# Ordering TensorE's work in a two-layer block: projection halves and evictions moved ahead of exponentials, and products whose result nobody reads placed ahead of waits

## The chip, the cores and the metric

The kernel runs on one core of a Trainium2 chip. The metric is the device time in microseconds from launch to end, the median of several executions. The core has a matrix engine (TensorE; PE in the rows, with its weight loads as PEld), VectorE (DVE), ScalarE (ACT), GpSimd (POOL), and SyncE (SP), which here issues DMAs. The engines run their own instruction streams and meet at counting semaphores.

## What is computed

A decoder block with three kinds of token mixing side by side, twice, with fp32 data; 1024 tokens, a model width of 1024.

```python
for layer in range(2):
    h = _rms_norm(x, attn_norm[layer])
    (d_q, d_k, d_v, m_cq, m_ckv, m_krope, r_q, r_k, r_v, r_g) = _split_cols(h @ w_in[layer])
    o_diff = _diff_attention(d_q, d_k, d_v, ...)      # 4 heads, (softmax(q1 k1) - lam * softmax(q2 k2)) @ v, RMS norm
    o_mla = _mla(m_cq, m_ckv, m_krope, ...)           # 4 heads, q and k/v from normed latents, 64 + 32 columns
    o_ret = _retention(r_q, r_k, r_v, r_g, ...)       # 4 heads, chunks of 128, decayed state, silu gate
    x = x + jnp.concatenate([o_diff, o_mla, o_ret], axis=-1) @ w_out[layer]
    h = _rms_norm(x, ffn_norm[layer])
    x = x + (silu(h @ w_gate[layer]) * (h @ w_up[layer])) @ w_down[layer]
return _rms_norm(x, final_norm)
```

Both attentions are causal, and rotary embeddings are applied to their queries and keys and to those of the retention.

## The kernel before, in words

**Precision.** Every large product is three products of rounded operands: high x high, high x low, low x high. ScalarE rounds an operand to its high part, VectorE or GpSimd subtracts it for the low part. So each thing that TensorE makes and later multiplies goes through an eviction, a high part and a low part first.

**Stages of a layer** (one loop over the two layers in every engine): norm and transposes of the rows; projection with w_in, differential attention and MLA in one overlapped run; retention; w_out; norm; the feed-forward block, whose gate and up products are arranged as seven products of half sizes (as in Strassen's scheme, in the order 1, 2, 6, 7, 5, 4, 3) so that sums of halves are needed as operands; down projection.

**Units and steps.** Differential attention runs over units a = head x 8 + i, a tile of 128 queries each, long tiles first; `T` is 8. `DIFF_STEPS` runs from -8, because step a also projects unit a + 8 (queries, keys and values of the next head) in two halves, `diff_project(a + T, 0)` and `(…, 1)` (L791), with three rounded products for each of four blocks of the contraction, twelve for a half. The half goes to one bank, `Z_BANK`, which ScalarE evicts and frees (`z_free`). Step a of the main loop (L885 on) issues on TensorE: the scores of unit a (`diff_scores`, L805, which wait at its start for the exponentials of the units before, `s_exp`), the first projection half, the transposes of the probabilities of unit a - 1 (`diff_probs`; L836; they wait for VectorE's combination of the two softmaxes, `p_ready`, L1783), the second half, transposes of a new query-key pair, the output of unit a - 1. Where a is a multiple of 8 a new head's keys are read and the scores stand at the end of the step. The MLA units (32 as well, `MLA_STEPS` of 35) run in the same way: scores, transposes of probabilities, half of a retention projection (`ret_project`), output of unit a - 2, back transposition of the output of a - 3 (`mla_back`, L961), and transposes of a next query-key pair (`mla_transpose`, L916 and L917). The retention projections have 16 units n, at steps a = 7 to 14 (n = 0 to 7) and 21 to 28 (n = 8 to 15), table `ret_unit_at`.

**Other engines in the same steps.** ScalarE: in the MLA steps the high part of the probabilities, the exponential of unit a (L1322), then the eviction of the projection of the step into `r_z` (L1481), which frees `Z_BANK`. VectorE: the negated row maxima (`negated_max`, L1765), the combination, the low parts of the probabilities (`low_probs`, L1790), the output of a unit (`mla_take`, L1802), rotary products for the retention (`ret_rotate`). GpSimd: the sum of the rotary products, the scaled MLA output `m_mx` (L2366), the low parts of the feed-forward weights (L2448). SyncE's queue carries the DMAs; the mixed output makes a round trip through device memory (`mixed_scratch`).

**Products that nobody reads** exist already: `keep_clock(n)` (L979 to L983) issues n products of the 128 x 128 identity with a 512 column operand into `Z_BANK` at the last MLA steps and in the retention stage; the next real product overwrites the bank.

## Time and profile before

| what | value |
|---|---|
| median of 3 executions | 2674.77 us (2673.97 to 2679.45) |
| profiled execution | 2675.09 us, span 2673.3 us |
| mean granted TensorE clock in it | 0.983 |
| PE busy | 2536.8 us, 95% of the span, 13020 instructions |
| PE weight loads (PEld) | 2174.8 us, beside PE |
| VectorE (DVE) | 1534.9 us, 57% |
| ScalarE (ACT) | 1094.8 us, 41% |
| GpSimd (POOL) | 1013.3 us, 38% |
| DMA | 242.68 MB, mean 91 GB/s |

The 40 slices of the span show PE at 9 tenths in all but a few: 5 in the first, 8 in one in the middle, 7 in the last; the granted clock rounds down to 9 tenths everywhere but the last slice. Busy time alone says which engine bounds the kernel, and not what a move brings: for that the waits of this engine, the granted clock and what lies around each wait are read. In a row of a windows view stand the stretch, its length, the busy time (and instructions) of PE, PEld, DVE, ACT and POOL, the granted clock as a share of 2.4 GHz, the DMA share and GB/s.

### The profile page before, as it was taken

How to read it: one execution, taken by the hardware profiler on the slowest of the kernel's cores; microseconds unless marked ns; L12 is line 12 of the kernel's file. 1: busy time of each engine (PE TensorE's matmuls, PEld its weight loads, DVE VectorE, ACT ScalarE, POOL GpSimd, SP SyncE). 2: the span in 40 equal slices, each digit the busy share in tenths (PEclk: the TensorE clock that was granted, in tenths of full speed). 3: DMA queues.
4: the chain of work that ended last, by engine and by line, in shares of the span. 5: the costliest groups of instructions: out<-in, count | busy, mean ns of one | idle time of the engine just before them, and what ended most of it. 6: DMA issues, size and time to landing. Idle time of an engine off the chain costs nothing. (4 is left out here: it accounts for less than half of the span.)

```text
span 2673.3 us, 42984 instructions
## 1 busy us (share of the span) xinstructions
PE 2536.8 (95%) x13020; PEld 2174.8 (81%) x13020; DVE 1534.9 (57%) x3045; ACT 1094.8 (41%) x2503; POOL 1013.3 (38%) x1161
## 2 busy tenths in 40 slices
PE   5999989999899999999989999999998999999997
PEld 5999967878688888888879998777786888888886
DVE  4666555382655454577656765454727455445785
ACT  4444544272522222344444455433625222223444
POOL 2455432174254544301034555221823444441012
PEclk9999999999999999999999999999999999999998
DMA  5111011023233333473331101011232333236533
GB/s 180 29 34 35 20 37 38 5 89 142 71 107 96 97 114 106 175 268 97 103 110 31 37 19 41 5 38 46 81 124 65 113 108 111 83 109 244 207 97 122
DMA packets 238651, 242.68 MB, mean 91 GB/s; under 512 B 27904, under 2 KB 171008, under 8 KB 238464
## 3 DMA queue, kind: packets, MB, share of 16 engines
q1 hardware_dynamic: 238464, 240.43, 27.9%
q8 instruction: 88, 1.44, 0.2%
q14 instruction: 99, 0.81, 0.1%
HBM read 172.75 MB, written 67.63 MB: 90 GB/s over the span
## 5 line engine op out<-in xcount | busy, mean ns | idle before, releaser
L2448 POOL TENSOR_TENSOR fw_a_lo<-fw_a_raw,fw_a_hi 128x512 fp32r<-128x512 f32 x132 | 180.0, 1365 | 458.9 <-DVE fw_s_raw L2031 458.9
L2448 POOL TENSOR_TENSOR fw_s_lo<-fw_s_raw,fw_s_hi 128x512 fp32r<-128x512 f32 x176 | 229.9, 1320 | 52.7 <-ACT fw_s_hi L1521 52.7
L733 PE MATMUL banks<-ht_hi,da_hi 128*128 128x512 f32 x496 | 192.9, 389 | 0.0
L733 PE MATMUL banks<-ht_lo,da_hi 128*128 128x512 f32 x496 | 192.9, 389 | 0.0
L733 PE MATMUL banks<-ht_hi,da_lo 128*128 128x512 f32 x496 | 192.9, 389 | 0.0
L733 PE MATMUL banks<-w_diff_hi,ht_hi 128*128 128x384 f32 x512 | 180.8, 353 | 6.3 <-DVE ht_lo L1708 4.3
L733 PE MATMUL banks<-w_diff_hi,ht_lo 128*128 128x384 f32 x512 | 172.6, 337 | 0.0
L733 PE MATMUL banks<-w_diff_lo,ht_hi 128*128 128x384 f32 x512 | 172.4, 337 | 0.0
L2276 POOL TENSOR_TENSOR qk_rot<-rope_a,rope_b 128x512 f32<-128x512 f32 x64 | 82.6, 1291 | 210.1 <-DVE rope_b L1737 210.1
L1765 DVE TENSOR_REDUCE stats<-banks 128x1 f32<-128x1024 f32 (+3 forms) x192 | 138.5, 748 | 31.5 <-PE banks L934 26.7
L733 PE MATMUL banks<-h_t_hi,fw_s_hi 128*128 128x512 f32 x352 | 139.4, 396 | 11.2 <-DVE h_t_lo L2035 8.2
L1595 ACT ACTIVATE u_two<-u_two 128x512 f32<-128x512 f32 x42 | 26.6, 632 | 283.0 <-DVE u_two L2142 283.0
L733 PE MATMUL banks<-h_t_lo,fw_s_hi 128*128 128x512 f32 x352 | 138.9, 395 | 0.0
L733 PE MATMUL banks<-h_t_hi,fw_s_lo 128*128 128x512 f32 x352 | 138.8, 394 | 0.0
L733 PE MATMUL banks<-ht_hi,fw_a_hi 128*128 128x512 f32 x352 | 137.3, 390 | 0.0
L733 PE MATMUL banks<-ht_hi,fw_a_lo 128*128 128x512 f32 x352 | 137.0, 389 | 0.0
L733 PE MATMUL banks<-ht_lo,fw_s_hi 128*128 128x512 f32 x352 | 136.9, 389 | 0.0
L733 PE MATMUL banks<-ht_lo,fw_a_hi 128*128 128x512 f32 x352 | 136.9, 389 | 0.0
L733 PE MATMUL banks<-ht_hi,fw_s_lo 128*128 128x512 f32 x352 | 136.9, 389 | 0.0
L733 PE MATMUL banks<-ht_hi,fw_s_hi 128*128 128x512 f32 x352 | 136.9, 389 | 0.0
L2099 DVE TENSOR_TENSOR da_lo<-da_raw,da_hi 128x512 fp32r<-128x512 f32 x154 | 117.3, 762 | 22.5 <-ACT da_hi L1572 22.5
L1333 ACT ACTIVATE pt_hi<-banks 128x512 fp32r<-128x512 f32 (+1 forms) x96 | 43.7, 489 | 208.1 <-PE banks L836 208.1
(357 smaller groups left out, 7469.0 us busy)
## 6 DMA issues: line engine op xcount, KB each, us to landing
da_raw<-act_scratch SPq DMA_DIRECT2D x154, 256.0 KB, 2.6
fw_a_raw<-in_w_gate_dram SPq DMA_DIRECT2D x88, 256.0 KB, 3.1
act_scratch<-act_s SPq DMA_DIRECT2D x66, 256.0 KB, 3.0
w_diff_raw<-in_w_in_dram SPq DMA_DIRECT2D x24, 512.0 KB, 6.2
fw_a<-in_w_up_dram SPq DMA_DIRECT2D x44, 256.0 KB, 3.2
fw_a_raw<-in_w_up_dram SPq DMA_DIRECT2D x44, 256.0 KB, 2.9
act_scratch<-act_zero SPq DMA_DIRECT2D x44, 256.0 KB, 2.4
act_scratch<-act_one SPq DMA_DIRECT2D x44, 256.0 KB, 2.8
```

What stands on the lines that cost most here:

```text
L733: mm = pe.matmul(bank, lhsT, rhs, start=first and i == 0, stop=last and i == len(pairs) - 1, skip_group_check=resumes)
L1333: act.activation(hi[:, b:b + n, :], banks[:, TR_BANKS[r % 2], 0:n * P].rearrange("p (b n) -> p b n", n=P), ACT.Copy).then_inc(S["tr_hi"], 1)
L1595: act.activation(u2[1 - m][:], u2[1 - m][:], ACT.Silu).then_inc(S["u_g1"], 1)
L1765: dve.tensor_reduce(neg_max[:, a % 2, m:m + 1], SCORE[j % 2][:, 0:(t + 1) * P], AX_X, ALU.max, negate=True)\
L2099: dve.tensor_tensor(a[1][:], a[2][:], a[0][:].bitcast(F32), ALU.subtract)
L2276: return pool.tensor_tensor(dst[:] if copies > 1 else dst[:].unsqueeze(2), a, b, ALU.add)
L2448: pool.tensor_tensor(w[1][:], w[2][:], w[0][:].bitcast(F32), ALU.subtract).then_inc(S["f_lo"], 1)
```

## The change

It moves steps in the written order of the engines and adds products:

- TensorE, differential attention: where a is one above a multiple of 8 the first projection half stands ahead of the scores of the step and not behind them.
- ScalarE, MLA: where a is a multiple of 8 the eviction into `r_z` stands ahead of the exponential (of the steps with a projection that is a = 8 and 24).
- VectorE, MLA: `ret_rotate` of a unit is called one step later and earlier in the step, ahead of the low parts; GpSimd's sum of the same unit is one step later too.
- TensorE: `keep_clock` is defined earlier in the layer and called at more places: 28 products ahead of the first transposes of a layer; 4 and 3 ahead of the first MLA scores; 3, 3 and 2 in MLA steps 15, 16 and 17 (a = 15, 16, 17; the sixteenth to eighteenth step), 4 ahead of the last back transposition of MLA; and 14, 12 and 9 ahead of products 6, 7 and 4 of the feed-forward's first pass. Two of them bring a wait on `z_free` with them, because they write `Z_BANK`.

```diff
--- before.py
+++ after.py
@@ -783,6 +783,13 @@
                         mm.then_inc(S["z_done"], 1)
 
 
+                def keep_clock(n, bank=Z_BANK):
+
+                    for _ in range(n):
+                        pe.matmul(banks[:, bank, :].rearrange("p (b n) -> p b n", b=4), ident_r[:],
+                                  ident_r[:].unsqueeze(1).to_broadcast([P, 4, P]), start=True, stop=True)
+
+                keep_clock(28, NORM_BANKS[-1])
                 transpose_rows(rows, "n_xn", 4)
                 transpose_rows(rows1, "n_xn", 8)
                 ring_empty()
@@ -884,9 +891,12 @@
 
                 for a in DIFF_STEPS:
 
+                    if a % T == 1:
+                        diff_project(a + T, 0)
                     if 0 <= a < DIFF_UNITS and a % T:
                         diff_scores(a)
-                    diff_project(a + T, 0)
+                    if a % T != 1:
+                        diff_project(a + T, 0)
                     diff_probs(a - 1)
                     if a >= DIFF_UNITS - 1 and a - DIFF_UNITS < 1:
                         mla_transpose_latents(a - DIFF_UNITS + 1)
@@ -967,7 +977,11 @@
                     if u < T + 2:
                         mla_up(u - 2)
                     if u >= 4:
+                        if u == T + 3:
+                            pe.wait_ge(S["z_free"], L * PER["z_free"] + Z_RET)
+                            keep_clock(4)
                         mla_transpose(u - 4)
+                keep_clock(3)
                 pe.wait_ge(S["u_free"], L * PER["u_free"] + T)
                 pe.wait_ge(S["m_nope"], L * PER["m_nope"] + T)
                 def ret_project(a, part):
@@ -975,12 +989,6 @@
                     if a in ret_unit_at:
                         n = ret_unit_at[a]
                         project(Z_RET + n, n % T, CH_RET + n // T, w_ret, 4 * P, (part,))
-
-                def keep_clock(n, bank=Z_BANK):
-
-                    for _ in range(n):
-                        pe.matmul(banks[:, bank, :].rearrange("p (b n) -> p b n", b=4), ident_r[:],
-                                  ident_r[:].unsqueeze(1).to_broadcast([P, 4, P]), start=True, stop=True)
 
                 for a in MLA_STEPS:
                     if a == MLA_UNITS - 2:
@@ -993,10 +1001,15 @@
                     mla_probs(a - 1)
                     if a >= MLA_UNITS - 2:
                         keep_clock(2)
+                    if a in (2 * T - 1, 2 * T, 2 * T + 1):
+                        pe.wait_ge(S["z_free"], L * PER["z_free"] + Z_RET + T)
+                        keep_clock(3 if a < 2 * T + 1 else 2)
                     ret_project(a, 1)
                     mla_output(a - 2)
                     if a < MLA_UNITS and a % T == 0:
                         mla_scores(a)
+                    if a == MLA_UNITS + 2:
+                        keep_clock(4)
                     mla_back(a - 3)
                     if a + T < MLA_UNITS:
                         mla_transpose(a + T)
@@ -1194,8 +1207,10 @@
                                     pe.wait_ge(S["h_lo"], L * PER["h_lo"] + 2)
                                 elif p == 6:
                                     pe.wait_ge(S["out_add"], L * PER["out_add"] + 2 * T)
+                                    keep_clock(14, 3)
                                     pe.wait_ge(S["h_lo"], L * PER["h_lo"] + 4)
                                 else:
+                                    keep_clock({7: 12, 4: 9}.get(p, 0), 3)
                                     pe.wait_ge(S["h_lo"], L * PER["h_lo"] + {7: 6, 5: 7, 4: 8, 3: 9}[p])
                             if not has_before and m == 1 and p == 1:
                                 pe.wait_ge(S["tr_free"], L * PER["tr_free"] + RING - 1)
@@ -1470,15 +1485,21 @@
                                             bias=r_nb[:, b, 2 * i + j:2 * i + j + 1], scale=r_rs[:, b, 2 * i + j:2 * i + j + 1])
                     st.then_inc(S["r_on"], 1)
 
-                for a in MLA_STEPS:
-                    if 0 <= a - 1 < MLA_UNITS:
-                        high_probs(DIFF_UNITS + a - 1, tile_of(a - 1), mpt_hi[(a - 1) % 2], 1)
-                    if 0 <= a < MLA_UNITS:
-                        exponentials(2 * DIFF_UNITS + a, mexpo[a % 2][:, 0:(tile_of(a) + 1) * P], a, 0, tile_of(a))
+                def ret_take_z(a):
                     if a in ret_unit_at:
                         n = ret_unit_at[a]
                         act.wait_ge(S["z_done"], L * PER["z_done"] + Z_RET + n + 1)
                         act.activation(r_z[n][:], banks[:, Z_BANK, :], ACT.Copy).then_inc(S["z_free"], 1)
+
+                for a in MLA_STEPS:
+                    if 0 <= a - 1 < MLA_UNITS:
+                        high_probs(DIFF_UNITS + a - 1, tile_of(a - 1), mpt_hi[(a - 1) % 2], 1)
+                    if a % T == 0:
+                        ret_take_z(a)
+                    if 0 <= a < MLA_UNITS:
+                        exponentials(2 * DIFF_UNITS + a, mexpo[a % 2][:, 0:(tile_of(a) + 1) * P], a, 0, tile_of(a))
+                    if a % T:
+                        ret_take_z(a)
                     if 0 <= a - 3 < MLA_UNITS:
                         ring[0] += 1
                     if a + T < MLA_UNITS:
@@ -1981,6 +2002,8 @@
                     mla_take(a - 3)
                     if a < MLA_UNITS and a % T:
                         negated_max(2 * DIFF_UNITS + a, a, 0, tile_of(a))
+                    if a - 2 in ret_unit_at:
+                        ret_rotate(ret_unit_at[a - 2])
                     if 0 <= a - 1 < MLA_UNITS:
                         low_probs(tile_of(a - 1), mpt_hi[(a - 1) % 2], mpt_lo[(a - 1) % 2])
                     if a < MLA_UNITS and a % T == 0:
@@ -1990,8 +2013,6 @@
                         mla_low(a + T)
                     mla_sum(a - 1)
 
-                    if a - 1 in ret_unit_at:
-                        ret_rotate(ret_unit_at[a - 1])
                     if a > MLA_UNITS:
                         ret_low_v(a - MLA_UNITS - 1)
 
@@ -2365,8 +2386,8 @@
                         pool.wait_ge(S["tr_free"], L * PER["tr_free"] + back_ring[a])
                         pool.tensor_tensor(m_mx[a % 2][:], m_sum[a % 2][:], inv_sum[:, a % 4, 0:1].to_broadcast([P, MLA_V]), ALU.mult)\
                             .then_inc(S["o_out"], 1)
-                    if step - 1 in ret_unit_at:
-                        n = ret_unit_at[step - 1]
+                    if step - 2 in ret_unit_at:
+                        n = ret_unit_at[step - 2]
                         pool.wait_ge(S["rope_ab"], L * PER["rope_ab"] + ROPE_RET + n + 1)
                         pool.tensor_tensor(r_rot[n], r_ab[0][:].rearrange("p v s d -> p v (s d)"),
                                            r_ab[1][:].rearrange("p v s d -> p v (s d)"), ALU.add).then_inc(S["rope_sum"], 1)
```

## Rows read from the trace of the kernel before

**Rows 1.** Waits of TensorE: engine, line, releaser: us in total, times, longest us.

```profile
PE banks L764 <- DVE rows L1696: 29.8, 2, 22.5
PE banks L733 <- DVE h_t_lo L2035: 13.7, 4, 4.1
PE banks L733 <- ACT expo L1322: 12.5, 8, 1.7
...
PE banks L733 <- ACT r_z L1481: 6.1, 4, 1.7
```

**Rows 2.** Windows: sixteen at the lower clock, and one behind: us, busy, PEclk.

```profile
1342.05:1348.87 6.82, 4.41 (x21) 4.41 (x22) 4.61 (x7) 3.42 (x6) 1.62 (x2) 0.50 1.08 381
...
sum 75.09, PE 67.39 PEld 55.70 DVE 45.73 ACT 24.25 POOL 10.61; mean PE 4.21 PEld 3.48 DVE 2.86 ACT 1.52 POOL 0.66
...
1348.87:1352.29 3.42, 1.49 (x13) 1.18 (x11) 3.39 (x6) 3.26 (x6) 0.03 (x1) 1.00 1.02 422
```

**Rows 3.** Timeline, differential loop: start, length (us), engine, instruction, [idle before <- releaser].

```profile
148.32 0.50 PE L733 MATMUL banks<-dk,dq_hi 128*128 128x512 f32 x1 [1.51 <-ACT expo L1322]
...
149.89 1.28 DVE L1783 SCALAR_TENSOR_TENSOR expo<-expo,stats 128x1024 f32<-128x1024 f32 x1
...
152.56 1.03 PE L836 MATMUL banks<-ident,expo 128*128 128x128 f32 x8
...
153.90 1.29 DVE L1790 TENSOR_TENSOR pt_lo<-banks,pt_hi 128x512 fp32r<-128x512 f32 x2 [0.40 <-ACT pt_hi L1333]
...
210.83 0.50 PE L733 MATMUL banks<-dk,dq_hi 128*128 128x512 f32 x1 [1.51 <-ACT expo L1322]
...
216.64 1.03 PE L836 MATMUL banks<-ident,expo 128*128 128x128 f32 x8
```

**Rows 4.** Timeline, MLA steps 8 and 24 of the first layer, PE and ACT.

```profile
394.83 1.11 ACT L1322 ACTIVATE mexpo<-banks,stats 128x1024 f32<-128x1024 f32 x1 [5.34 <-DVE stats L1765]
...
396.57 0.50 PE L733 MATMUL banks<-w_ret_hi,ht_hi 128*128 128x512 f32 x1 [1.42 <-ACT r_z L1481]
...
399.45 1.03 PE L836 MATMUL banks<-ident,mexpo 128*128 128x128 f32 x8
...
502.34 0.79 PE L733 MATMUL banks<-w_ret_hi,ht_hi 128*128 128x512 f32 x1 [1.65 <-ACT r_z L1481]
...
506.78 1.04 PE L836 MATMUL banks<-ident,mexpo 128*128 128x128 f32 x8
```

**Rows 5.** Timeline, three of the products that keep_clock issues, end of MLA.

```profile
545.02 0.95 PE L982 MATMUL banks<-ident_r 128*128 128x512 f32 x3
```

**Rows 6.** Timeline, low parts of the normed rows, start of the second layer.

```profile
1346.34 3.31 DVE L1708 SCALAR_TENSOR_TENSOR ht_lo<-banks,stats,ht_hi 128x512 fp32r<-128x512 f32 x4 [1.93 <-ACT ht_hi L1270]
```

**Rows 7.** Timeline, first MLA scores and their mask, first layer.

```profile
354.98 0.49 PE L733 MATMUL banks<-mk_hi,mq_hi 96*128 96x512 f32 x1 [1.12 <-DVE mk_lo L1868]
...
357.19 0.31 PE L934 MATMUL banks<-mask_r,ident_r 128*128 128x128 f32 x1
```

**Rows 8.** Timeline, MLA step 16, first layer.

```profile
448.98 0.79 PE L953 MATMUL banks<-mpt,m_v 128*128 128x256 f32 x2 [1.82 <-DVE m_out L1802]
...
452.13 0.31 PE L934 MATMUL banks<-mask_r,ident_r 128*128 128x128 f32 x1
```

**Rows 9.** Timeline, the last back transposition of MLA, both layers.

```profile
547.22 0.32 PE L961 MATMUL banks<-ident,m_out 128*128 128x128 f32 x1 [1.26 <-DVE m_out L1802]
...
1864.09 0.55 POOL L2366 TENSOR_TENSOR m_mx<-m_sum,stats 128x64 f32<-128x64 f32 x2 [6.13 <-DMA mixed_scratch<-m_mx]
...
1865.43 0.47 PE L961 MATMUL banks<-ident,m_out 128*128 128x128 f32 x1 [2.93 <-DVE m_out L1802]
```

**Rows 10.** Timeline, start of the feed-forward products, first layer.

```profile
720.56 0.60 PE L733 MATMUL banks<-h_t_hi,fw_a_hi 128*128 128x512 f32 x1 [2.74 <-DVE h_t_lo L2035]
...
725.99 1.30 POOL L2448 TENSOR_TENSOR fw_a_lo<-fw_a_raw,fw_a_hi 128x512 fp32r<-128x512 f32 x1 [31.40 <-DVE fw_s_raw L2031]
...
727.75 0.39 PE L733 MATMUL banks<-ht_hi,fw_a_hi 128*128 128x512 f32 x1
```

## The prediction

> **What bounds the kernel.** I read the totals first, then TensorE's waits, the granted clock and the timeline around each wait. TensorE is busy nearly all of the span, so another engine's time counts only where it ends a wait of TensorE, and each wait is followed to what is late next.
>
> TensorE's waits by releaser [rows 1]: 29.8 us on the normed rows at the two layer starts (one of 22.5), 12.5 in eight waits for an exponential, 6.1 in four for r_z, 13.7 in the feed-forward start. The second loss is the clock: sixteen stretches at 0.50, besides the last norm, sum to 75.09 us, with 67 us of TensorE work in them [rows 2]. So 1.2 GHz costs up to 34 us, less where another engine sets the pace. Each stretch follows a wait or a cluster of short waits. Of the eight exponential waits of 1.5 to 1.7 us three were followed by a fall, five not.
>
> **1. Projection half ahead of the scores (a % 8 == 1, eight places).** Before: the wait of 1.51 us ends at 148.32, scores to 150.4, twelve projection products, p_ready from the combination of 149.89 + 1.28 = 151.17, transposes at 152.56 [rows 3]. After: the half (about 2.1 us, from 150.4 to 152.56) starts where the wait stood, 146.8, and ends at 148.9; the scores follow to 151.0. Its bank is free, since the eviction of the unit before it came earlier in every queue. Late next is p_ready, at 151.2, so transposes start 1.35 earlier, not 1.51; at each layer's first place 1.3. Sum 8 x 1.34 = 10.7. The low bound is VectorE's order: its low parts start at 153.90 after an idle 0.40, so the maxima in front of them, which this edit doesn't move, end at 153.5, and each place gives 0.4 if that chain is the bound; the high bound is the whole wait, 1.51. I take 1.34, because output products come only after another projection half, which covers the low parts.
>
> **Clock there.** From the end of the wait to the transposes takes 4.24 us at full clock (148.32 to 152.56) and 5.81 after a fall (210.83 to 216.64) [rows 3]: 1.57 a fall, three falls, 4.7. Without a wait there I expect none.
>
> **2. r_z evicted ahead of the exponential (a = 8 and 24).** The eviction stands behind an exponential that needs scores yet to come, while its own bank was done some 3 us before. Moved ahead, it delays nothing: ScalarE is idle there. TensorE saves 1.42 and 1.65 a layer [rows 4], 6.1 in all; the transposes behind the half need the exponential, which ends at 394.83 + 1.11 = 395.9, and the half now ends at 399.45 - 1.42 = 398.0, so nothing surfaces. The second place has a fall in both layers: twelve products take 2.88 us from 396.57 to 399.45 at full clock, 4.44 from 502.34 to 506.78: 1.56 each, 3.1. Together 9.2.
>
> **3. Unread products.** Three of them take 0.95 us with a last one of some 0.47, so 0.235 each at full clock [rows 5], 0.43 at half. 82 a layer, 164 in all: 38.5 us, free only under a wait. Place by place:
> - Layer start: 28 x 0.235 = 6.6 under 7.3 in the second layer. The transposes then run at full clock and the first low part starts about 0.45 earlier; the four of them took 3.31 [rows 6] at the pace of slow transposes, against 2.7 at VectorE's own. 1.0, and 0.5 of it kept aside for a fall in the gaps that stay before the first projection. In the first layer they take 28 x 0.43 = 12 us at half clock, under 22.5: nothing gained or lost.
> - Before the first MLA scores: 4 and 3 products under waits of 1.83 and 1.12. Six score products started at 354.98 and the mask came at 357.19, 2.2 us [rows 7]; half of the 2.88 of rows 4 is 1.4. 0.8 in the first layer, where the fall came early, 0.4 in the second: 1.2. The exponential's chain behind it moves by the same.
> - MLA steps 16 to 18: 3, 3 and 2. With the rotation (about 0.95 us) no longer at the end of VectorE's step, m_out comes earlier, but the low parts behind the moved rotation come 0.3 later, and half of the gain returns: 0.5 a layer. The wait of 1.82 at 448.98 is followed by output, scores and mask until 452.13, 3.15 us at half clock [rows 8]; at full clock 1.9. The first three products come only after step 15's wait, so the clock may have fallen before them: I take 1.3 a layer of 0.5 to 2.1, 2.6 in all. Those of step 17 lie under a wait of 1.2; step 18 has 0.2 free, and costs 0.2 a layer.
> - Before the last MLA transpose: 4, 0.9 us under 1.26 and 2.93. The wait ends with GpSimd and VectorE behind a DMA landing [rows 9], which no product hastens. The second layer fell there and needed 2.0 us more than the first to its first retention product: between 0 and 2.0, taken as 1.0.
> - Feed-forward start: 14, 12 and 9 (3.3, 2.8, 2.1 us) under 4.1, 1.5 and 2.7. The twelve fit although their wait was 1.5: the product before them ran at half clock and now ends 2.6 earlier, while the wait's end is VectorE's. The third fall slowed twelve products from 720.56 on by about 1.6. Late next: the weights of the second half wait for GpSimd's 725.99 + 1.30 = 727.3 [rows 10], a chain from VectorE's sums that TensorE doesn't set. TensorE started them at 727.75 [rows 10], so 0.35 a layer is left, 0.7.
> - Fresh falls where a stretch is thin (behind the MLA start): 0.5 lost.
>
> **Rotation later on GpSimd.** It is one step later and read only in the retention stage; POOL's queue there waits for DMAs, and the last unit is still done four steps before its use. Nothing. SP's queue is not passed by any moved step.
>
> **Sum.** 10.7 + 4.7 + 9.2 + 0.5 + 1.2 + 2.6 + 1.0 + 0.7 - 0.4 - 0.5 = 29.7. The profiled execution took 2675.09 (span 2673.3), 0.3 above the median. 2675.1 - 29.7 = 2645.4; on the median 2645.1.
>
> **Rivals.**
> - Full gain (0.10): no fall in MLA steps 16 to 18, at the MLA end or a layer start: 1.6 + 1.0 + 0.5 + 0.5 more, 2641.5.
> - The diff waits come back (0.13): VectorE's maxima set the pace and each place gives 0.4 instead of 1.34 [rows 3], 7.5 less: 2652.6. For it: the maxima don't move. Against: between its steps VectorE idles, and TensorE had no other wait in that loop but 0.5 a head.
> - The clock falls all the same (0.19). The clock parts of the MLA start, steps 16 to 18, the MLA end and the layer start (1.2 + 1.6 + 1.0 + 0.5 = 4.3) go, and three fresh falls at 1.57 cost 4.7: 2654.1. For it: three of eight equal waits fell, so a fall hangs on where the wait lies, and waits of about 1 to 2 us stay.
> - Transposes leave the clock at half (0.03): at both layer starts the gain of 0.5 goes and the projection starts slow, twice 1.6: 2648.8. Against it: in 1342.05 to 1348.87 the engine ran transposes alone, and from 1348.87 on the row shows 1.00 [rows 2].
> - Slower (0.02): the unread products aren't covered, their price being 38.5. It decides once more than 29.7 / 38.5, or 77%, of their time lies on the path, in the layer start and the feed-forward start above all (28 + 35 of 82 a layer). Against it: every one but those of step 18 stands at a wait whose end another engine sets; 2684 if none were covered.
> - The moves do nothing (0.02): p_ready and z_free bind at once: within 3 us of before.
>
> The Trainium skill, TensorE: Matmul & The Clock Gate, section Part 4: PE-mode transpose, says that the full clock doesn't engage for transposes. By that rule the fourth rival holds; this case's trace contradicts it with the row of 1348.87. The same page's section Back-to-back issue gap gives an isolated 512-column product 0.216 us; by that the unread products would cost 35.4, an estimate, and fit the more easily, where the row has 0.235.
>
> **How the numbers follow.** Forecast 0.51, 2645.1. Its own bounds are 2641 to 2650. The range reaches up over the second and third rival and down by what a luckier phase of the clock gives: 2637 to 2655. A measurement can tell about 0.2%, 5.3 us. All cases but the last two are faster by more: 0.95; same 0.03, slower 0.02.
>
> **What would show it.** The eight exponential waits and the four for r_z gone, with a small wait for expo (L836 from DVE L1783) in place of the first; the sum of slow stretches down from 75 to some 30; no slow stretch in the diff loop; in the feed-forward start a new wait of 1 us for GpSimd's fw_a_lo. Wrong would be: new waits at L828 in the diff loop, slow stretches that only moved, or waits by products behind the unread ones that begin later than before, relative to their releaser.

## The result, and the profile after

The changed kernel takes 2656.52 us (median of 4, 2654.81 to 2659.85), the kernel before beside it 2677.11; the ratio is 0.9933, with a 95% interval of 0.9918 to 0.9947. It is faster by 0.67%, some 18 us, where 30 were forecast, and lies 1.5 us above the range. The profiled execution took 2655.61 us, 19.5 less than that of before.

The head of the page of the changed kernel, busy time and the clock in 40 slices:

```profile
span 2653.8 us, 43318 instructions
...
PE 2555.7 (96%) x13184; PEld 2191.7 (83%) x13184; DVE 1533.7 (58%) x3045; ACT 1095.6 (41%) x2503; POOL 1014.2 (38%) x1161
...
PEclk8999999999999999999999999999999999999999
```

TensorE has 164 products more and is busy 19 us longer, in a span that is 19.5 us shorter. Its waits by releaser, to be read against [rows 1]:

```profile
PE banks L926 <- DVE mpt L1811: 13.1, 7, 4.8
PE banks L764 <- DVE rows L1717: 10.4, 3, 9.5
PE banks L789 <- DVE u_two L2135: 7.8, 2, 3.9
...
PE banks L843 <- DVE expo L1804: 3.8, 8, 0.7
...
PE banks L733 <- DVE h_t_lo L2056: 1.8, 2, 0.9
```

The eight waits for an exponential and the four for r_z are gone, and a small one for the combination (L843 from expo, 3.8 us in eight) has taken the place of the first, as forecast. Two lines were not forecast: 13.1 us at L926, the query-key transposes of MLA, with one wait of 4.8, and 7.8 us in front of L789, which is the line of the unread products. The stretches at the lower clock, the last norm left out (columns as in [rows 2]; one of the eight rows, and their sum):

```profile
444.98:451.81 6.83, 6.53 (x24) 5.63 (x25) 4.95 (x11) 4.66 (x9) 3.61 (x4) 0.50 0.02 5
...
sum 40.97, PE 32.58 PEld 29.46 DVE 29.29 ACT 21.80 POOL 14.86; mean PE 4.07 PEld 3.68 DVE 3.66 ACT 2.73 POOL 1.86
```

75 us have become 41, where some 30 were forecast, and none of the eight lies in the differential loop.

**Where the time went, place by place.** The order of TensorE's instructions hardly differs between these kernels, so each instruction can be matched with its twin in the trace of before, and the difference of the two start times read before and behind a place. The table gives what each place added (+) or took away (-) against the one profiled execution of the kernel before, first layer / second layer, worked out from the traces of one execution each. A stretch in which the granted clock is at 0.50 is called a fall of the clock here. The labels are those of the experiments below.

| place | forecast | changed | changed_again | moves_only | rotation_undone | both_mended | fed_once |
|---|---|---|---|---|---|---|---|
| layer start | 0 / -0.5 | +1.7 / -0.7 | +1.5 / +0.8 | +0.6 / +1.8 | +1.1 / -0.6 | +1.6 / +1.7 | +1.7 / +0.9 |
| differential loop | -10.1 / -5.3 | -9.1 / -4.4 | -9.1 / -4.4 | -9.1 / -4.4 | -9.1 / -4.4 | -9.1 / -4.5 | -9.1 / -4.4 |
| start of MLA | -0.8 / -0.4 | -0.8 / -0.3 | +1.8 / -0.4 | -0.8 / +1.0 | -0.8 / -0.3 | -0.8 / +2.2 | -0.7 / -0.3 |
| r_z, a = 8 | -1.4 / -1.4 | -1.6 / -1.7 | -1.7 / -1.7 | -1.6 / -1.6 | -1.6 / -1.6 | -1.6 / -1.6 | -1.6 / -1.6 |
| MLA steps 16 to 18 | -1.1 / -1.1 | +2.9 / +2.4 | +2.5 / +2.3 | +1.6 / +1.7 | -1.6 / -1.6 | -1.5 / -1.5 | -1.6 / -1.6 |
| r_z, a = 24 | -3.2 / -3.2 | -3.4 / -3.4 | -3.4 / -3.4 | -3.4 / -3.4 | -3.4 / -3.4 | -3.4 / -3.4 | -3.4 / -3.4 |
| end of MLA | 0 / -1.0 | -0.2 / -4.0 | -0.1 / -3.9 | +2.5 / -1.4 | -0.1 / -3.9 | -0.1 / -3.8 | -0.1 / -4.0 |
| feed-forward start | -0.35 / -0.35 | +1.4 / +1.7 | +2.5 / +1.6 | -0.1 / 0.0 | +1.6 / +1.6 | -0.1 / -0.1 | -0.1 / -0.1 |
| all, the rest included | -29.7 | -19.5 | -15.0 | -16.4 | -27.3 | -25.4 | -28.6 |

The rows of the two moves repeat to 0.1 us in every kernel. The others don't, and the experiments are about them.

The first of the moves at its second place, TensorE and VectorE, against [rows 3]:

```profile
147.68 0.39 PE L733 MATMUL banks<-dk,dq_hi 128*128 128x512 f32 x1
...
148.78 1.28 DVE L1804 SCALAR_TENSOR_TENSOR expo<-expo,stats 128x1024 f32<-128x1024 f32 x1
...
150.12 1.09 PE L843 MATMUL banks<-ident,expo 128*128 128x128 f32 x8 [0.47 <-DVE expo L1804]
```

The combination ends at 148.78 + 1.28 = 150.06 and the transposes start at 150.12: p_ready is what is late next. They come 2.44 us earlier than in [rows 3], 1.10 of that already gained ahead of the place. So they come 1.34 earlier by the place alone, the forecast's number, and 0.2 of it come back in the instructions behind them: 1.1 are left.

### The profile page after: what moved, and what is told of

Same layout as the page of the kernel before. It is cut to its first block and busy times, and to the rows that moved or that the text cites. A ratio compares the mean times of both kernels' runs of the same rounds, so it can differ in the third digit from the quotient of the medians.

```text
span 2653.8 us, 43318 instructions
## 1 busy us (share of the span) xinstructions
PE 2555.7 (96%) x13184; PEld 2191.7 (83%) x13184; DVE 1533.7 (58%) x3045; ACT 1095.6 (41%) x2503; POOL 1014.2 (38%) x1161
## 5 line engine op out<-in xcount | busy, mean ns | idle before, releaser
L2387 POOL TENSOR_TENSOR m_mx<-m_sum,stats 128x64 f32<-128x64 f32 x64 | 19.0, 299 | 274.8 <-DVE m_sum L1910 248.1
```

The source lines that it names most:

```text
L2387: pool.tensor_tensor(m_mx[a % 2][:], m_sum[a % 2][:], inv_sum[:, a % 4, 0:1].to_broadcast([P, MLA_V]), ALU.mult)\
```

## The experiments

All times in us, with the ratio to the kernel before beside each and its 95% interval. The kernel before had medians of 2674.5 to 2676.3 in these comparisons.

| label | median | ratio | interval |
|---|---|---|---|
| rotation_undone | 2650.44 | 0.9910 | 0.9893 to 0.9927 |
| sum_first | 2650.45 | 0.9910 | 0.9893 to 0.9927 |
| twelve_early | 2657.01 | 0.9933 | 0.9918 to 0.9949 |
| no_28 | 2663.28 | 0.9963 | 0.9948 to 0.9977 |
| moves_only | 2658.17 | 0.9925 | 0.9906 to 0.9943 |
| products_only | 2669.49 | 0.9966 | 0.9954 to 0.9977 |
| rotation_only | 2679.02 | 1.0018 | 0.9995 to 1.0040 |
| both_mended | 2649.83 | 0.9896 | 0.9878 to 0.9914 |
| changed_again | 2660.10 | 0.9945 | 0.9932 to 0.9959 |
| early_once | 2655.72 | 0.9928 | 0.9914 to 0.9941 |
| mla_ends_bare | 2661.79 | 0.9947 | 0.9934 to 0.9961 |
| starts_fed | 2646.93 | 0.9893 | 0.9877 to 0.9908 |
| before_28 | 2671.68 | 0.9988 | 0.9976 to 0.9999 |
| bare_again | 2663.72 | 0.9955 | 0.9940 to 0.9970 |
| fed_once | 2645.57 | 0.9887 | 0.9868 to 0.9907 |
| fed_none | 2648.46 | 0.9898 | 0.9878 to 0.9918 |
| bare_small | 2660.04 | 0.9934 | 0.9920 to 0.9949 |
| fed_small | 2644.35 | 0.9886 | 0.9870 to 0.9901 |

### 1. The rotation and the queue of GpSimd

The timeline of the changed kernel around MLA step 16, three engines:

```profile
434.01 0.74 POOL L2392 TENSOR_TENSOR r_z<-r_a,r_b 128x256 f32<-128x256 f32 x1
442.92 0.29 POOL L2387 TENSOR_TENSOR m_mx<-m_sum,stats 128x64 f32<-128x64 f32 x1 [8.16 <-DMA mixed_scratch<-m_mx]
443.17 0.72 POOL L2392 TENSOR_TENSOR r_z<-r_a,r_b 128x256 f32<-128x256 f32 x1
...
443.93 0.29 DVE L1929 TENSOR_TENSOR r_z<-r_z,stats 128x128 f32<-128x128 f32 x1 [5.70 <-POOL r_z L2392]
...
444.81 0.28 DVE L1811 TENSOR_TENSOR mpt<-banks,mpt 128x128 fp32r<-128x128 f32 x1
...
445.14 0.45 PE L926 MATMUL banks<-ident,m_q 128*96 128x128 f32 x1 [4.80 <-DVE mpt L1811]
```

GpSimd's scaling waits 8.2 us for a transfer. Its sum of the rotary products, one step later than before, now stands behind that. VectorE's rotation of the next unit writes the buffers that the sum reads (`r_ab`, there is one pair) and waits for it, 5.7 us; the low probabilities, now behind the rotation, are late, and so is TensorE, 4.8 us in the first layer and 4.7 in the second.

rotation_undone puts both back (shortened; the remarks are not in the code):

```diff
-                    if a - 2 in ret_unit_at:                 # VectorE, ahead of low_probs
-                        ret_rotate(ret_unit_at[a - 2])
+                    if a - 1 in ret_unit_at:                 # at the end of the step, as before
+                        ret_rotate(ret_unit_at[a - 1])
-                    if step - 2 in ret_unit_at:              # GpSimd, as before
+                    if step - 1 in ret_unit_at:
```

> The changed kernel with the rotation of the retention back where it was on VectorE and GpSimd; every product and every other move stays. Theory: in MLA step 16 of the changed kernel VectorE's rotation waits for GpSimd's sum of the unit before, which now stands behind the scaling of step 15, and that one waits 8.2 us for a mixed_scratch transfer to land; the low probabilities behind the rotation are late and TensorE waits 4.8 us (L926 from mpt). Undone, that wait goes in both layers, and the steps 16 to 18 give the 1 us a layer that their products were forecast to give instead of costing 3.6 and 3.3; given back is the 0.9 a layer that the steps 9 to 15 gained. Some 7 us shorter than the changed kernel: 2648.5, about 28 below before. Rival, the added products and their wait on z_free in steps 15 to 17 cause the stall: unchanged, 2656, with the wait of 4.8 us still there.

2650.44, 1.9 above the theory's number. The same place in its trace, GpSimd and TensorE:

```profile
435.11 0.72 POOL L2392 TENSOR_TENSOR r_z<-r_a,r_b 128x256 f32<-128x256 f32 x1 [1.51 <-DVE r_b L1758]
442.41 0.29 POOL L2387 TENSOR_TENSOR m_mx<-m_sum,stats 128x64 f32<-128x64 f32 x1 [6.58 <-DMA mixed_scratch<-m_mx]
...
440.59 0.27 PE L926 MATMUL banks<-ident,m_q 128*96 128x128 f32 x1
```

GpSimd still waits 6.6 us for the transfer, but the sum is done ahead of it and nobody waits: the transposes of L926 follow at 440.59. Steps 16 to 18 go from +2.9 and +2.4 to -1.6 and -1.6, and the fall of the clock there is gone too. The added products are all still in place, so the rival is ruled out.

sum_first leaves VectorE as changed and puts GpSimd's `rope_sum` block ahead of the scaling in each step.

> The changed kernel with GpSimd's sum of the rotary products ahead of the scaling of the same step, so that it no longer stands behind the transfer that the scaling waits for; VectorE's order stays as changed. Theory: the wait of 4.8 us goes as with the rotation undone, and the 0.9 us a layer of steps 9 to 15 stays as well: some 9 us shorter than the changed kernel, 2647. If instead the place of the rotation in VectorE's own step does the harm, the wait stays and the time is 2656.

2650.45. The wait is gone as well, and steps 16 to 18 give 2.4 in each layer, 0.8 more than with the rotation undone, as expected; the median is 3.4 above the expected one, and the profiled execution shows a slower first layer start (+2.5) and a fall at the first start of MLA (+1.7). It is GpSimd's queue that did the harm, not VectorE's order.

rotation_only is the kernel before with the rotation moved and nothing else.

> The kernel before with the rotation of the retention moved alone, on VectorE and GpSimd. Theory: the wait behind GpSimd's scaling, and so behind a transfer of mixed_scratch, comes without any added product: a wait of 4 to 5 us of TensorE at L916 in both layers, 3 to 4 us a layer, since the fall of the clock there is paid before as well: 2682. Rival, it needs the added products of steps 15 to 17: within 2 us of before.

2679.02, 1.8 parts in a thousand above before with an interval that reaches to no change; in its trace the steps 16 to 18 cost +2.4 and +3.4, with waits of up to 3.8 us at L916. The mechanism needs no product. The median rose by less than expected, and the trace shows what stood against the loss: five falls of the kernel before are missing in it, at places whose code is the same, against one new one in the differential loop (section 4).

### 2. Twelve products behind a wait instead of under it

The feed-forward start of the changed kernel, TensorE, against [rows 10]:

```profile
701.44 4.37 PE L789 MATMUL banks<-ident_r 128*128 128x512 f32 x12 [3.93 <-DVE u_two L2135]
705.64 0.39 PE L733 MATMUL banks<-h_t_hi,fw_s_hi 128*128 128x512 f32 x1
```

In the code a wait for u_s2 stands ahead of the place where the twelve were put. TensorE is idle 3.9 us, the clock falls, and then twelve products that nobody reads take 4.2 us, most of it at 1.2 GHz, and no wait hides them. twelve_early issues them ahead of that wait (shortened):

```diff
+                            if p == 7 and m == 0 and not has_before:
+                                keep_clock(12, 3)
                             if this:
                                 pe.wait_ge(S[this], ...)
-                                    keep_clock({7: 12, 4: 9}.get(p, 0), 3)
+                                    keep_clock({4: 9}.get(p, 0), 3)
```

> The changed kernel with the twelve unread products of the feed-forward start ahead of the wait for u_s2 instead of behind it. Theory: in the changed kernel TensorE waits 3.9 us for VectorE's u_two and only then issues the twelve, at half clock, 4.2 us that nothing hides, of which 1.5 a layer reach VectorE's chain. Ahead of the wait they take 2.8 us under it, the clock stays at 2.4 GHz, and the next real products start 4.1 earlier: 1.5 to 2 us a layer, 3 to 4 in all, 2653. Rival, the chain of VectorE sets the time there in any case: within 1 us of the changed kernel.

2657.01, no shorter than the changed kernel, which is the rival's number. The place itself went as the theory said: it gave -0.1 in both layers instead of +1.4 and +1.7. In the same execution the first start of MLA, whose code is untouched, cost 1.7 where the changed kernel's profile has -0.8, and the first layer's start 1.2 more. So 3 us were gained and taken back elsewhere, in this execution. In the trace of both_mended (rotation back, twelve ahead) the first real product starts after a wait of 1.15 us at full clock:

```profile
697.08 0.49 PE L733 MATMUL banks<-h_t_hi,fw_s_hi 128*128 128x512 f32 x1 [1.15 <-DVE u_two L2137]
```

> The changed kernel with the rotation back in its place and the twelve products of the feed-forward start ahead of the wait for u_s2. Theory: the 6 us of the first and the 3.2 us that the second gave by places (1.6 a layer) add up: 2647. Rival, by the medians the twelve brought nothing: 2650, as with the rotation undone alone.

2649.83: the rival's number. Both edits hold at their places (-1.5 and -0.1), and falls at the second layer's start (+1.7) and its start of MLA (+2.2) make these two places 4.8 us worse than in rotation_undone. Twice, then, the medians show nothing of the 3.2 us that this edit gives at its place, and both profiles have falls elsewhere instead. Whether the edit brings them about or it is chance is open.

### 3. Moves alone, products alone

moves_only is the kernel before with the projection and r_z moves and nothing else.

> The kernel before with the two moves alone: the projection half ahead of the scores where a % 8 is 1, and r_z evicted ahead of the exponential at a = 8 and 24; no added products, rotation as before. Theory: these two carry the whole gain of the change. In the changed kernel the eight places gave 14.1 us (three falls of the clock among them) and the four evictions 9.9 (two falls), 24 in all, while the products and the rotation together cost more than they gave: 2651, shorter than the changed kernel's 2656. Rival, the falls only move to other places once the waits are gone and no product stands there: 4 to 7 us of the 24 come back as at the start of MLA and of the second layer, 2656.

2658.17, 2.2 above the rival's number. The moves give their 23.5 us by places, and 7.1 come back on balance: in falls at steps 16 to 18 (+1.6, +1.7), at the second layer's start (+1.8) and its start of MLA (+1.0), and at the first end of MLA (+2.5), where GpSimd also waits longer for a transfer (section 5). In the feed-forward start it has no product and -0.1 / 0.0, as both_mended with its products has -0.1 / -0.1. So the 14, 12 and 9 products are worth nothing there even where they are well placed. That fits a time that VectorE's chain sets; no run shortens that chain.

products_only leaves out the moves and the rotation.

> The kernel before with the added products alone; projection, r_z eviction and rotation as before. Theory: 3.2 us from MLA steps 16 to 18, 3.8 at the end of MLA in the second layer, some 1.5 at the two starts of MLA and that of the second layer, less 3.2 in the two feed-forward starts and 1 to 2 at the first layer's start: 3 to 5 us shorter than before, 2671. Rival, where the clock falls is set by what the core did earlier, so that 28 early products move the falls of the whole run: then the sum by places does not hold, and the time lies more than 4 us from 2671, on either side.

2669.49 (2662 to 2674): 1.5 below the theory's number, but not for its reasons alone. By places: -1.6 twice in steps 16 to 18, -3.8 at the second end of MLA, +2.6 twice in the feed-forward start and +2.5 at the first layer's start, as the theory has it in kind; and -3.0 in the first layer's differential loop and -1.5 at r_z, a = 24, of the second, where nothing was changed and falls of the kernel before are missing.

mla_ends_bare takes out the 4, 3 and 4 at the two ends of MLA.

> The changed kernel without the 4 and 3 products ahead of the first MLA scores and without the 4 ahead of the last back transposition. Theory: at the end of MLA in the second layer 2.8 of the 3.8 us gained belong to these four products, at the two starts 1.2, and falls come at more of these places: 4 us longer than the changed kernel, 2660.5. Rival, the end of MLA is quicker only because the mixed_scratch transfer lands sooner, as GpSimd's chain behind the earlier steps is shorter: within 1.5 us of the changed kernel.

2661.79 against 2660.10 for the changed kernel beside it, intervals that overlap: by the medians neither theory nor rival (2660.5; within 1.5 us of the changed kernel) is settled. By places the theory is wrong: the end of MLA in the second layer is still 3.4 quicker than before, where 2.8 of 3.8 were to be lost. Most of the gain there does not belong to the products.

### 4. One code, two patterns of falls

> The changed kernel once more, with a profile of its own, to see how far the falls of the clock at one place are a matter of the execution. Theory: the short waits at the start of MLA are followed by a fall in some executions of the same code and not in others, so this profile may show one at 343 to 350 us or at the same place of the second layer where the first had none, and the median stays at 2656.5 within 2. Rival, the places of the falls belong to the code: the same stretches at 0.50 as in the first profile, none at the starts of MLA.

2660.10, 3.6 above the first median, a little more than the 2 allowed. Its profile has two rows at the lower clock where the first has none:

```profile
353.73:360.56 6.83, 6.35 (x27) 6.04 (x28) 3.69 (x8) 4.54 (x10) 4.01 (x2) 0.50 0.00 0
...
1353.84:1357.25 3.41, 3.34 (x10) 3.35 (x11) 0.75 (x5) 0.20 (x1) 0.00 (x0) 0.50 0.00 0
```

The first is worth 1.8 + 0.8 = 2.6 us in the table. Whether the short waits of a place are followed by a fall differs between executions of one code. One profile shows what a fall costs; it does not show that a place is safe.

starts_fed is both_mended with 8 products ahead of the second transposes of a layer, 6 ahead of its first projection, 3 and 3 in the second MLA step.

> Rotation back in its place, the twelve ahead of u_s2, and unread products also under the waits that stay at the starts: 8 ahead of the second transposes of a layer, 6 ahead of its first projection, 3 and 3 in the second MLA step. Theory: in the kernel with the first two edits alone the clock fell at the start of the second layer (1.7 lost where 0.5 was gained elsewhere) and at its start of MLA (2.2 lost against 0.4 gained), 4.9 us; with these waits covered the falls stay away: 2645.5. Rival, the falls come back at the next thin place, as before: 2650.

2646.93, and the four executions lie within 2.5 us. No fall at a start of MLA; the layer starts are no quicker (+3.7 / +1.2).

**The same in the kernels without the moves.** The table measures against one execution of the kernel before, and its falls are of that execution. Three kernels have the differential loop and the r_z evictions as before: rotation_only, products_only and before_28 (section 5). TensorE's eight waits for the exponential are the same in all four, to the last digit; rotation_only:

```profile
PE banks L733 <- ACT expo L1322: 12.5, 8, 1.7
```

But three of the eight were followed by a fall in the profile of before, one in rotation_only (at another place), one in products_only and two in before_28. The place that took 5.81 us from 210.83 on in [rows 3] took 4.26 in rotation_only, behind the same wait of 1.51:

```profile
210.38 0.50 PE L733 MATMUL banks<-dk,dq_hi 128*128 128x512 f32 x1 [1.51 <-ACT expo L1322]
...
214.64 1.03 PE L836 MATMUL banks<-ident,expo 128*128 128x128 f32 x8
```

At r_z, a = 24, before has a fall in both layers, products_only and before_28 in one, rotation_only in none. So of the 23.5 us of the moves, 7.8 (three falls of 1.57, two of 1.56) are falls that the same code may or may not have; 15.7 are waits. What the moves do for certain is to take the places away: in the 16 kernels with them no profile has a fall at any of these twelve places.

### 5. Twenty-eight instructions

no_28 drops `keep_clock(28, NORM_BANKS[-1])`.

> The changed kernel without the 28 products at the start of a layer. Theory: in the first layer the granted clock was 1.00 before TensorE had done anything, the 28 end 9.5 us before the rows come, the clock falls in that gap, and the first projection starts late and slow: 1.66 us lost. In the second layer they gain about 0.4. Without them 1.66 - 0.4 = 1.3 us shorter, 2655, and the first transposes of the first layer run at a granted clock of 1.00. Rival, the 28 are worth their forecast of 0.5 to 1.0 us in the second layer and cost nothing in the first: 1 us longer.

2663.28: both wrong, 6.8 us longer than the changed kernel. The first layer's start cost 2.3 without them, so they are not what costs there; in the 20 traces it varies between 0.0 and 3.7, with the same code in many. early_once has the 28 once ahead of the loop over the layers.

> The changed kernel with the 28 products once, ahead of the loop over the layers, so that the first layer has them as changed and the second has none. Without them in both layers the time was 6.8 us above the changed kernel. Theory: what counts is the second layer, where the transposes then run at half clock and the stretch behind the start of the layer is thin: 5 to 7 us above the changed kernel, 2662. Rival, the first layer's 28 set at which places the clock falls through the whole run: within 2 us of the changed kernel, 2657.

2655.72: the rival, 4.4 below the changed kernel beside it and 8 below the kernel without any of them, which was run once more in the next comparison:

> The changed kernel without the 28 products in either layer, once more. Theory: 2663 as before, 7 us above the 2655.7 with the 28 once, since the early products matter for the whole run. Rival, the 2663 came from the chip and the executions of that call: 2657 to 2660.

2663.72, as the first time. before_28 adds the 28 once to the kernel before, fed_once and fed_none are starts_fed with them once and without any.

> The kernel before with 28 unread products once, ahead of the loop over the layers, and nothing else. Theory: the products of the first 13 us matter for the whole run, by where the clock falls later: 4 us or more shorter than before, 2671 or less. Rival, they matter only through the start of the first layer, which they end long before: within 1.5 us of before.

2671.68, faster by 0.01 to 0.24%. The median is 4.3 lower, which fits the theory's number, but not its reason: by places the gain is a quicker end of MLA in the second layer (-3.8, as in the changed kernel, with no product added there), and, in this profile, falls that are missing at the first start of MLA (-0.8), in the first differential loop (-1.5) and at r_z, a = 24 (-1.5).

> The mended kernel with its fed starts, the 28 products once ahead of the loop and none at the second layer's start. Theory, from the changed kernel, where this was 4.4 us shorter than 28 in both layers: 2643. Rival, the second layer's 28 are worth their 0.5 to 1 us where the other waits of its start are covered: 2648.

> The same without the 28 products in either layer. Theory: 4 us or more above the same with them once. Rival, with hardly a fall left in the run there is nothing for the early products to move: within 1.5 us of the same with them once.

2645.57 and 2648.46, with no overlap of single executions: 2.9 us for 28 products that end some 10 us before TensorE's first real work. Both times lie between theory and rival. By places the two differ by over 0.6 at one alone, the end of MLA: -0.1 / -4.0 with the 28, +1.2 / -2.6 without. There TensorE hangs on GpSimd and that on a landing. The DMA rows of the 9.4 us from the issue of the 2 MB of w_out on, fed_none (the last column is us to landing):

```profile
q8 instruction: 1, 0.02, 0.7%
...
w_o_raw<-in_w_out_dram SPq DMA_DIRECT2D x1, 2048.0 KB, 9.2
```

and the same stretch of fed_once, which has no instruction row:

```profile
w_o_raw<-in_w_out_dram SPq DMA_DIRECT2D x1, 2048.0 KB, 7.9
```

And GpSimd's scaling behind it, first in fed_none, then in fed_once:

```profile
532.33 0.54 POOL L2395 TENSOR_TENSOR m_mx<-m_sum,stats 128x64 f32<-128x64 f32 x2 [5.70 <-DMA mixed_scratch<-m_mx]
```

```profile
531.14 0.55 POOL L2399 TENSOR_TENSOR m_mx<-m_sum,stats 128x64 f32<-128x64 f32 x2 [4.37 <-DMA mixed_scratch<-m_mx]
```

A load of program code (q8, 0.02 MB) falls into the weight load in fed_none and not in fed_once. GpSimd waits for a small transfer of the mixed output that is issued 2 to 3.5 us behind the weight load. The 20 traces have 40 such places, two each. In the 26 without a q8 load between the issue of the weights and the landing of this transfer, it landed 8.8 to 9.1 us after that issue. The other 14 are:

- The six kernels without the 28 (before, no_28, bare_again, moves_only, rotation_only, fed_none), both layers of each. In eleven of these the code load began 4.0 to 8.3 us after the issue, and the transfer landed after 10.1 to 10.7 us, but for one case with 9.0 (before, first layer). In one, the second layer of bare_again, it began after 0.4 us, and the landing came after 9.1.
- mla_ends_bare, both layers. It has the 28, but 11 products fewer within the loop. The code load began after 0.6 us, and the landing came after 9.4.

no_28 and bare_again are one code. In their second layers the code load began 5.5 and 0.4 us after the issue, and GpSimd's scaling, in this order, shows it:

```profile
1854.46 0.55 POOL L2386 TENSOR_TENSOR m_mx<-m_sum,stats 128x64 f32<-128x64 f32 x2 [4.67 <-DMA mixed_scratch<-m_mx]
```

```profile
1853.21 0.55 POOL L2386 TENSOR_TENSOR m_mx<-m_sum,stats 128x64 f32<-128x64 f32 x2 [3.54 <-DMA mixed_scratch<-m_mx]
```

The end of MLA is at -2.6 in the first and at -3.8 in the second. So the delay goes with a code load that begins 4 us or more behind the issue, and the number of instructions in the program decides whether and where there is one. That they do it by moving the code of the loop is the likely reading, which no trace shows directly. Then it should not matter what the 28 are. Both of the last kernels have 28 transposes of the identity, a quarter of the columns, once ahead of the loop.

> The changed kernel without the 28 products in either layer, with 28 transposes of the 128 x 128 identity once ahead of the loop instead. Theory: it is the work of the 28 wide products that matters, so a quarter of the columns does little: 2661 to 2664. Rival, it is the number of instructions ahead of the loop, that is where the program's code lies: 2656, as with the 28 wide products once.

> The mended kernel with its fed starts and 28 transposes of the identity once ahead of the loop in place of the 28 wide products. Theory: 2648.5, as without any. Rival, the number of instructions counts: 2645.6, as with the 28 wide products once.

fed_small: 2644.35, 1.2 below the rival's number and the lowest of all; end of MLA -0.1 / -4.0, no q8 row. bare_small: 2660.04 (2654.6 to 2662.6), between the two; its end of MLA is 0.0 / -3.8 as in early_once, and in its profile, its slowest execution, the two starts of MLA have falls (+1.6, +2.3) that early_once has not. For the end of MLA it is the number of instructions that counts, not their work. How much of the 8 us between bare_again and early_once is that, and how much falls, is not settled: steps 16 to 18 hang on a transfer there too (+3.6 and +3.1 in the first layer without the 28, +2.2 to +2.9 with them), but the starts of MLA (+0.7, -0.8, +2.1, +2.1 without) have no transfer in their chain.

The Trainium skill, Runtime: NRT & Kernel Launch, section Instruction fetch mechanics, says that an engine's sequencer fetches its program in blocks of 16 KiB over a DMA queue of its own, at a cost that is mostly hidden. The q8 row agrees in size. The 1.1 to 1.8 us by which the transfer landed later in ten cases are a cost that is not hidden, on a data transfer and not on the fetch itself.

## Why the prediction was wrong

The direction and the mechanism of the two moves were right, the time was not: 10.2 us too short against the profiled execution. Step by step, from the table:

- **Projection half first.** Right: 13.5 of 15.4. The transposes came 1.34 earlier, as forecast, but 0.2 came back behind them, which leaves 1.1 a place. The other 4.7 are the three falls; that they were there to be saved is a matter of the one execution of before (section 4).
- **r_z first.** Right: 10.1 where 9.2 were forecast, two falls among it, of which the same holds.
- **"Rotation later on GpSimd ... Nothing."** Wrong, and the largest error: steps 16 to 18 cost 5.3 instead of giving 2.2, which is 7.5 us. Against rotation_undone, where they give 1.6 a layer, the rotation costs 4.5 and 4.0. The prediction asked who reads the sum and found the retention stage. It did not ask who overwrites its operands: VectorE's next rotation waits for the sum, because there is one pair of buffers. It saw that GpSimd's queue waits for transfers and took that for a cover, but the moved sum now stands behind that wait (8.2 us).
- **Feed-forward start.** Wrong, 3.8 us: "the twelve fit" took them to lie under the wait for u_two; they stand behind it, and none of the three groups brought anything there.
- **Layer starts.** 1.7 too short in the first, 0.2 too long in the second. The first start varies as much with the same code.
- **Steps 16 to 18, the products themselves.** Right in kind: 1.6 a layer in rotation_undone, 1.1 forecast.
- **End of MLA.** 4.2 where 1.0 was forecast, and for another reason. "a DMA landing, which no product hastens" was right of the products' work and wrong of their number: with 28 more instructions no program load fell among these transfers. In the second layer of the kernel before, GpSimd waited 6.13 [rows 9]; in before_28, with no product near, 4.41, and the fall behind it is gone too. For the forecast this was luck: without it the changed kernel would have missed the range by some 3 us more.
- **Rivals.** "The clock falls all the same" (0.19) named 2654.1 with three fresh falls. It was at work in every kernel but the fed ones; in the profiled execution of the changed kernel it was not what made the difference. The forecast took one execution's falls for properties of the places.
- The wait for fw_a_lo of 1 us that was to be seen is in both_mended (0.98), where TensorE is early enough, and not in the changed kernel.

Mended (rotation back, twelve ahead of the wait, products also under the waits of the starts, 28 small instructions once; fed_small), the kernel takes 2644.35, ratio 0.9886: what the prediction expected of the change as it was. sum_first's order in it, some 1.6 us by its places, was not run.

## What to carry to other kernels

When a step moves later in a queue, list who waits for it in either sense: readers of its result, and writers of its operands. Then list what it now stands behind. An unread product is free only if it is issued ahead of the wait: find the first wait instruction of the place in the engine's written order, not the place where the profile shows the idle time. Sum a change by places against matched instructions. Profile one code more than once before pricing a fall of the clock, in the kernel before above all: a gain that is read against one execution holds that execution's falls.

## What the runs showed of the hardware

- The same wait may or may not be followed by the clock at 1.2 GHz. Short waits of about 1 us in the start of MLA: -0.8 and +1.8 in one code, 2.6 us apart. The eight waits of 1.5 to 1.7 us for an exponential, in four kernels with the same loop: seven falls behind 32 waits, at changing places, 1.57 us each.
- A small transfer queued behind a 2 MB weight load landed 8.8 to 9.1 us after the issue of the weights where no program load (0.02 MB) fell between (26 cases). It landed after 10.1 to 10.7 us in ten of eleven cases in which a program load began 4.0 to 8.3 us after that issue, and after 9.1 to 9.4 in the three in which it began within 0.6 us. With 28 instructions more ahead of the loop, no program load fell there.
- Transposes at full clock: right behind the 28 products, at a granted clock of 1.00, 16 of them took 1.97 us, 0.12 each, where 32 took 5.90, 0.18 each, in the kernel before, most of them at 1.2 GHz. There TensorE ran transposes alone, and the clock rose while they ran [rows 2]. The Trainium skill, TensorE: Matmul & The Clock Gate, section Part 4: PE-mode transpose, says that the full clock doesn't engage for transposes, the rule that the prediction weighed. It does not hold for these:

```profile
1327.94 6.60 PE L789 MATMUL banks<-ident_r 128*128 128x512 f32 x28
1335.28 1.97 PE L764 MATMUL banks<-ident,rows 128*128 128x128 f32 x16 [0.74 <-DVE rows L1717]
```
